# Cross attention in f32r parts, the conv half of a mixer norm inside the projections, and another order at the end of short expert items

### What does this kernel compute?

```python
SEQ, D_MODEL, MEM_LEN, CONV_WIDTH = 1024, 1024, 256, 512    # 8 stick heads of 64, 4 cross heads of 256
def hybrid_mixer(h, w_in, w_conv, g_conv_out, g_sb_out, w_out):
    u, gate_b, gate_c, q, k, v = jnp.split(h @ w_in, splits, axis=-1)
    y_conv = rms_norm(short_gated_conv(u, gate_b, gate_c, w_conv), g_conv_out)   # over 512 channels
    o = stick_breaking_attention(heads(q), heads(k), heads(v)).transpose(0, 2, 1, 3)
    y_sb = rms_norm(o, g_sb_out.reshape(SB_HEADS, SB_HEAD_DIM)).reshape(bsz, S, SB_WIDTH)  # over 64
    return jnp.concatenate([y_conv, y_sb], axis=-1) @ w_out
def memory_cross_attention(h, m, w_xq, w_xkv, w_xo):
    s = jnp.einsum("bqhd,bkhd->bhqk", q, k).astype(jnp.float32) * (XA_HEAD_DIM ** -0.5)
    p = jax.nn.softmax(s, axis=-1).astype(v.dtype)
    return jnp.einsum("bhqk,bkhd->bqhd", p, v).reshape(bsz, S, XA_WIDTH) @ w_xo
def moe_ffn(...):      # softmax over the top 4 of 32 experts, 1024 tokens
    g = jnp.minimum(gu[:, 0::2], 7.0); up = jnp.clip(gu[:, 1::2], -7.0, 7.0)
    return ((up + 1.0) * (g * jax.nn.sigmoid(g * 1.702))) @ w_down[e] + b_down[e]
# x += mixer(norm(x)); x += cross(norm(x), norm(mem)); x += moe(norm(x)); out = norm(x)
```

### Which lines change?

1. Projections: in the units after the conv gates ScalarE squares `k.y` (8 operations), VectorE adds the squares (6), TensorE averages them with two f32 products, ScalarE takes two roots, VectorE two reciprocals and eight scalings, all with `k.k` as scratch. The mixer norms then only split `k.y` into parts and treat the stick half, with Ln and Exp in place of root and reciprocal; `out` has four buffers.
2. Cross attention: queries, keys, values and turned probabilities are split, and both products run as `mm3`. The queries of the last two heads are kept whole and split in loop steps 5 to 13. The reduction gives the negated maximum, and half of the scalings of the probabilities go to ScalarE. The loop's lags grow from 2 and 3 to 3, 5 and 6.
3. Short expert items: the next item's first x parts come ahead of two weight splits, the last activation turn comes right after the first down quarter, and the second down quarter comes after the row turns.

Projections (ScalarE, VectorE, VectorE, TensorE):

```diff
+                    if n == Y_SQUARES:
+                        act.wait_ge(conv_step, 24)
+                        for th in range(2):
+                            for f in range(4):
+                                evacuated(act, index[("b", f, th)])
+                                nc.scalar.activation(squares[th][:, f, :], k.y[:, f, th * N:(th + 1) * N], ACT.Square
+                                                     ).then_inc(squared, 1)
+                    if n == Y_MEANS:
+                        for th in range(2):
+                            act.wait_ge(y_means, th + 1)
+                            nc.scalar.activation(squares[th][:, 1, :], ps[:, th, :], ACT.Sqrt, bias=k.eps[:, 0:1]
+                                                 ).then_inc(y_roots, 1)
...
+                    if n == Y_SCALED:
+                        for th in range(2):
+                            dve.wait_ge(y_roots, th + 1)
+                            nc.vector.reciprocal(squares[th][:, 2, :], squares[th][:, 1, :]).then_inc(y_inv, 1)
+                        for th in range(2):
+                            dve.wait_ge(y_inv, th + 1)
+                            for f in range(4):
+                                here = k.y[:, f, th * N:(th + 1) * N]
+                                nc.vector.scalar_tensor_tensor(out=here, in0=here, scalar=wc[:, 3, f:f + 1],
+                                                               in1=squares[th][:, 2, :], op0=ALU.mult, op1=ALU.mult
+                                                               ).then_inc(y_scaled, 1)
+                        dve.wait_ge(y_scaled, 8)
...
+                    if n == Y_SQUARES:
+                        for th in range(2):
+                            parts_of = squares[th]
+                            for step_, (a, b) in enumerate(((0, 1), (2, 3), (0, 2))):
+                                dve.wait_ge(squared, 4 * th + max(a, b) + 1)
+                                if step_ == 2:
+                                    dve.wait_ge(y_sums, 3 * th + 2)
+                                nc.vector.tensor_tensor(parts_of[:, a, :], parts_of[:, a, :], parts_of[:, b, :], ALU.add
+                                                        ).then_inc(y_sums, 1)
...
+                    if n == Y_MEANS and groups[g - 2][0] == n and groups[g - 3][0] != n:
+                        pe.wait_ge(means_made, 1)
+                        for half in range(2):
+                            pe.wait_ge(y_sums, 3 * half + 3)
+                            nc.tensor.matmul(ps[:, half, :], mean[:, :], squares[half][:, 0, :], start=True, stop=True
+                                             ).then_inc(y_means, 1)
                     if g >= BK:
```

Mixer norms, the new side (ScalarE, TensorE, VectorE):

```diff
+
+                def squares(th):
+                    for f in range(G):
+                        nc.scalar.activation(sq[:, G * th + f, :], k.o[:, f, cols(th)], ACT.Square).then_inc(sq_done, 1)
+
+                def conv_high(th):
+                    for f in range(4):
+                        nc.scalar.copy(k.act_hi[:, f, cols(th)], k.y[:, f, cols(th)]).then_inc(conv_hi, 1)
+
+                def inverses(th):
+                    act.wait_ge(ss_done, G * (th + 1))
+                    nc.scalar.activation(log[:, th, :], ps[0:R, th, :], ACT.Ln, bias=k.eps[0:R, 0:1]
+                                         ).then_inc(log_done, 1)
+                    act.wait_ge(log_done, th + 1)
+                    nc.scalar.activation(inv[:, th, :], log[:, th, :], ACT.Exp, scale=-0.5).then_inc(inv_done, 1)
+
+                squares(0)
                 act.wait_ge(turned, 1)
                 nc.scalar.copy(spread[:, :, :], ps[0:R, 2:2 + G, 0:P]).then_inc(table_done, 1)
+                conv_high(0)
+                inverses(0)
+                squares(1)
+                inverses(1)
+                conv_high(1)
+                for n in range(2 * G):
                     act.wait_ge(out_done, n + 1)
+                    nc.scalar.copy(k.act_hi[:, 4 + n % G, cols(n // G)], out[:, n % 4, :]).then_inc(head_hi, 1)
 
             @block.tensor
             def _(pe):
...
+                def sums(th):
+                    for f in range(G):
+                        pe.wait_ge(sq_done, G * th + f + 1)
+                        nc.tensor.matmul(ps[0:R, th, :], columns(weight, f), sq[:, G * th + f, :], start=(f == 0),
+                                         stop=(f == G - 1)).then_inc(ss_done, 1)
+
+                def spreads(th):
                     pe.wait_ge(inv_done, th + 1)
                     for g in range(G):
                         if th:
+                            pe.wait_ge(out_done, g + 1)
                         nc.tensor.matmul(ps[:, 2 + g, :], spread[:, g, :], inv[:, th, :], start=True, stop=True
                                          ).then_inc(spread_done, 1)
 
+                sums(0)
+                pe.wait_ge(table_done, 1)
+                spreads(0)
+                sums(1)
+                spreads(1)
+
...
+                V = nc.vector
+
+                def conv_low(n):
+                    f, c = n % 4, cols(n // 4)
+                    dve.wait_ge(conv_hi, n + 1)
+                    V.tensor_tensor(k.act_lo[:, f, c], k.y[:, f, c], k.act_hi[:, f, c].bitcast(f32), ALU.subtract
+                                    ).then_inc(conv_lo, 1)
+
+                def scaled(n):
+                    f, th = n % G, n // G
+                    dve.wait_ge(spread_done, n + 1)
+                    if n >= 4:
+                        dve.wait_ge(head_lo, n - 3)
+                    V.scalar_tensor_tensor(out=out[:, n % 4, :], in0=k.o[:, f, cols(th)], scalar=gt[:, f:f + 1],
+                                           in1=ps[:, 2 + f, :], op0=ALU.mult, op1=ALU.mult).then_inc(out_done, 1)
+
+                def head_low(n):
+                    f, c = 4 + n % G, cols(n // G)
+                    dve.wait_ge(head_hi, n + 1)
+                    V.tensor_tensor(k.act_lo[:, f, c], out[:, n % 4, :], k.act_hi[:, f, c].bitcast(f32), ALU.subtract
+                                    ).then_inc(head_lo, 1)
+
+                conv_low(0)
+                conv_low(1)
+                conv_low(2)
+                conv_low(3)
+                dve.wait_ge(g_in, 16)
+                for n in range(4):
+                    scaled(n)
+                for n in range(4):
+                    conv_low(4 + n)
+                for n in range(4):
+                    head_low(n)
+                    scaled(4 + n)
+                for n in range(4, 8):
+                    head_low(n)
 
 
```

Cross attention, the new side:

```diff
+        TURN, PV, OUT = 3, 5, 6
...
                     for m in range(4):
                         g = 4 * n + m
                         act.wait_ge(mm_done, g + 1)
+                        if n < DIRECT:
+                            nc.scalar.activation(q_hi[:, 2 * n + m // 2, group_cols(m)], ps[:, g % BK, :], ACT.Copy,
+                                                 scale=scale).then_inc(q_hi_done, 1)
+                        else:
+                            if n == 3 and m == 0:
+                                act.wait_ge(mk_lo_done, 1)
+                            nc.scalar.activation(kept[n - DIRECT][:, m // 2, group_cols(m)], ps[:, g % BK, :], ACT.Copy,
+                                                 scale=scale).then_inc(q_kept, 1)
                     if n + SL < 4:
                         k.ring.hi(act, first_unit + n + SL, w_hi[:, n % SL, :])
+                    elif n == 2:
+                        nc.scalar.copy(mk_hi, k.mk[:, :, :]).then_inc(mk_hi_done, 1)
+                for i in range(NSX + OUT):
                     if i < NSX:
+                        act.wait_ge(max_done, i + 1)
                         if i >= 4:
                             act.wait_ge(turned, i - 3)
+                        nc.scalar.activation(p[:, i % 4, :], ps[:, 4 + i % 2, 0:MEM], ACT.Exp,
+                                             bias=st[:, 0, i:i + 1], accum_out=st[:, 1, i:i + 1]
                                              ).then_inc(exp_done, 1)
+                    n = i - 1
+                    if 0 <= n < NSX and n % 2 == 0:
+                        act.wait_ge(inv_done, n + 1)
+                        nc.scalar.activation(p[:, n % 4, :], p[:, n % 4, :], ACT.Copy, scale=st[:, 2, n:n + 1]
+                                             ).then_inc(p_act, 1)
+                    if 1 <= i < 3:
+                        nc.scalar.copy(mv_hi[:, i - 1, :], k.mv[:, i - 1, :]).then_inc(mv_hi_done, 1)
+                    n = i - TURN
                     if 0 <= n < NSX:
                         act.wait_ge(turned, n + 1)
+                        if n >= 8:
+                            act.wait_ge(o_done, 2 * (n // 4 - 1))
+                        nc.scalar.copy(pt_part(pt_hi, n), turned_bank(n)).then_inc(pt_hi_done, 1)
+                    if 5 <= i < 13:
+                        j = i - 5
+                        src, (hi, lo) = kept_part(j)
+                        if j == 0:
```

(162 more changed lines are left out.)

108 lines of the change are left out of this document (31 added, 77 removed).

### Where does the old version spend its time?

How to read it: one execution, slowest core, us unless ns; L and a number is a source line. 1 busy time by engine, 2 the same in 40 slices (tenths; PEclk the granted TensorE clock), 3 DMA queues, 4 the chain that set the end, 5 groups by cost and what they waited for, 6 DMA issues and landing times. The chain is left out here.

```text
span 2668.2 us, 40362 instructions
## 1 busy us (share of the span) xinstructions
PE 2474.8 (93%) x13454; PEld 2091.5 (78%) x13455; DVE 1780.5 (67%) x2499; ACT 1518.6 (57%) x2042; POOL 318.0 (12%) x321
## 2 busy tenths in 40 slices
PE   7999979987899895999999999999999999999993
PEld 7888955536786684889888897899799899978782
DVE  6241178865304426888788887977978877879794
ACT  6201178863214312676766766766766766667674
POOL 0000033420000001021110201011011111010100
PEclk9999989998899995999999999999999999999996
DMA  8311100004210233898988989987988888899994
GB/s 268 111 48 48 32 1 1 1 1 166 86 41 0 90 111 106 290 313 254 308 267 296 313 253 303 314 264 234 349 276 259 277 284 264 253 295 320 296 319 169
DMA packets 362884, 525.48 MB, mean 197 GB/s; under 512 B 13633, under 2 KB 306498, under 8 KB 362274
## 3 DMA queue, kind: packets, MB, share of 16 engines
q1 hardware_dynamic: 351634, 485.56, 54.8%
q0 software_dynamic: 11184, 39.07, 6.2%
HBM read 485.39 MB, written 39.19 MB: 197 GB/s over the span
## 5 line engine op out<-in xcount | busy, mean ns | idle before, releaser
L1518 ACT CAST first_w_hi<-w_raw 128x2048 fp32r<-128x2048 f32 x256 | 518.4, 2048 | 51.1 <-PE ps L1929 51.1
L1891 PE MATMUL ps<-e_x_parts,first_w_hi 128*128 128x320 f32 x1824 | 477.6, 349 | 0.0
L1891 PEld LDWEIGHTS ps<-e_x_parts,first_w_hi 128*128 128x128 f32 x1824 | 343.6, 188 | 0.4
L1524 DVE TENSOR_TENSOR first_w_lo<-w_raw,first_w_hi 128x2048 fp32r<-128x2048 f32 x130 | 296.9, 2284 | 0.0
L1524 DVE TENSOR_TENSOR e_more_lo<-w_raw,first_w_hi 128x2048 fp32r<-128x2048 f32 x130 | 296.7, 2283 | 0.0
L1524 DVE TENSOR_TENSOR e_more_lo<-e_more_raw,e_more_hi 128x2048 fp32r<-128x2048 f32 x129 | 294.3, 2282 | 0.0
L1889 PE MATMUL ps<-e_x_parts,first_w_lo 128*128 128x160 f32 x1216 | 286.9, 236 | 1.2 <-DVE e_x_parts L1554 1.2
L1889 PE MATMUL ps<-e_x_parts,e_more_lo 128*128 128x160 f32 x1216 | 287.5, 236 | 0.0
L1518 ACT CAST e_more_hi<-e_more_raw 128x2048 fp32r<-128x2048 f32 x130 | 255.5, 1976 | 56.2 <-PE ps L1929 52.9
L1889 PEld LDWEIGHTS ps<-e_x_parts,first_w_lo 128*128 128x128 f32 x1216 | 234.0, 192 | 3.3 <-issue 1.8
L1889 PEld LDWEIGHTS ps<-e_x_parts,e_more_lo 128*128 128x128 f32 x1216 | 231.7, 191 | 0.0
(11 more groups left out here) (325 smaller groups left out, 5591.5 us busy)
## 6 DMA issues: line engine op xcount, KB each, us to landing
w_raw<-in_w_gate_up_dram SPq DMA_DIRECT2D x196, 1024.0 KB, 5.8
e_more_raw<-in_w_gate_up_dram SPq DMA_DIRECT2D x66, 1024.0 KB, 5.3
w_raw<-in_w_down_dram SPq DMA_DIRECT2D x64, 1024.0 KB, 6.1
e_more_raw<-in_w_down_dram SPq DMA_DIRECT2D x64, 1024.0 KB, 7.1
w_raw<-in_w_in_dram SPq DMA_DIRECT2D x12, 1024.0 KB, 5.2
w_raw<-in_w_xkv_dram SPq DMA_DIRECT2D x8, 1024.0 KB, 9.2
mix_y<-in_x_dram SPq DMA_DIRECT2D x8, 512.0 KB, 6.7
w_raw<-in_w_out_dram SPq DMA_DIRECT2D x4, 1024.0 KB, 5.0
```

The costliest lines, as they stand in the source:

```text
L1518: nc.scalar.copy(dst, src).then_inc(hi_done, 1)
L1524: nc.vector.tensor_tensor(dst, src, hi.bitcast(f32), ALU.subtract).then_inc(lo_done, 1)
L1891: last = nc.tensor.matmul(bank, w_hi[s][:, tile], xp[:, kk, :], start=False, stop=(kk == KT - 1), skip_group_check=True)
```

### What were the times without the change?

| | us |
|---|---|
| measured time, median of 3 | 2670.39 |
| profiled execution, its own time | 2669.98 |
| its span | 2668.2 |
| TensorE busy, matmul | 2474.8 (93%) |
| VectorE busy | 1780.5 (67%) |
| ScalarE busy | 1518.6 (57%) |
| mixer norms, first square to the last low part | 572.40 to 616.94 |
| cross attention after its query projection | 818.76 to 893.9 |

### Did it help?

The edit saved 0.75% of the run time.

The changed kernel takes 2649.74 us (median of 4 runs, 2647.71 to 2655.36) against 2670.19 us before; the ratio is 0.9925, with a 95% interval of 0.9908 to 0.9943. It is 20.5 us faster. The forecast was 2632 us, with a range of 2618 to 2648.

The account below looks back on a forecast made before the run. TensorE was taken to bound the kernel where the change acts, except in the mixer norms, where it mostly waits for ScalarE and VectorE. Norms -16, projections +2, cross attention -8 and short items -16 sum to -38: 2632 us, range 2618 to 2648.

Parts of the forecast that it names:

- the cross attention's size and sign: Cross attention loop: f32r products save TensorE time, splits load VectorE and ScalarE; a step at 1.85 us, minus 8 over 32.
- a loop bound by its chain: Cross loop: extra splits could make it chain-bound, 2.6 us a step, plus 16; slower overall had chance 0.02.
- the experts' term: Short expert items: new order puts 2.7 us of down product between producers and users, minus 16 us.
- f32r products against f32 products: Cross attention, 512 columns: an f32 pair product costs 0.88 us against three f32r matmuls at 0.22 us each.
- Norm stage: Mixer norms: half the squares and sums, two slow reciprocals and eight scalings dropped, from 44.5 us, minus 16.
- the estimate of 28 us: Mixer norms: length of the new stage's chain of squares, sums, Ln and Exp, spreads, scale, high and low steps.
- Projections: Projections: conv half's work falls where ScalarE and VectorE are mostly idle; TensorE gains only two f32 products, plus 2 us.
- Short items: Short expert items: 13 hold TensorE 1.3 us before a down quarter and about half a microsecond before the row turns; minus 16.
- the doubt: Short expert items: VectorE has about as much work as TensorE, so some of the 24 us may return.

### Why was the prediction wrong?

**The main cause of the measured outcome.** The kernel got 20.5 us faster because shorter expert items and the smaller norm stage gained (23.7 us and 14.6 us, each measured alone) and the cross attention took part of it back: with the old cross attention put back into the changed kernel it takes 2636.2 us, 13.6 us less than the 2649.7 us of the change. It costs because ScalarE and VectorE wait for each other in the order in which its loop has them: with two operations moved, and none taken out, the changed kernel takes 2634.2 us.

**The step that failed: the cross attention's size and sign.** The forecast set a step of the cross loop at 1.85 us and took 8 us off for 32 steps. The loop took 2.7 us a step (86.2 us for 32, its two ends included), and the stretch from the query projection to the next residual grew by 10.2 us. The forecast rightly had TensorE's work fall (18.9 us busy in 20 before, 16.0 after), and rightly saw that it stops being the limit. It then took the busy time of ScalarE and VectorE per step, about 1.75 us, as if both engines ran side by side. They were less busy than that (48.0 and 50.1 us in 32 steps, 1.5 and 1.6 us each), and a step still took longer, for they do not run side by side. In VectorE's order the next maximum stands behind a low part that waits for ScalarE's cast of the same step, which waits for this step's maximum. Also, the output's parts were moved to the step after the block of values products and had a step of 3.4 us there. At full clock a unit of four steps so takes 9.20 us, 0.3 us more than before the change. Two more costs had no term in the forecast. TensorE's clock fell to half level four times in the loop, in an estimate 5 to 6 us. And the loop's two ends grew by 4.8 us. The forecast did name a loop bound by its chain, at 2.6 us a step, as what would turn the result, and set it aside. It also had 2.1 us for a step before the change, where a unit of 8.95 us makes 2.24.

**How much of the miss that is.** In the trace the kernel gained 22.3 us where 38 was forecast. The cross attention missed by 18.2 us, the norm stage and the projections by 1.6, and the experts' term and the stages that the change does not touch gave 4 us more than their terms. That 2632 and 18.2 add up to nearly the 2649.7 us measured is luck, for the other parts cancel.

**What shows it.** Moving only the low part one step later made plain steps of 1.1 and 1.4 us out of 1.65 and 2.05 but left the kernel at 2648.1 us. Moving only the output parts one step earlier gave 2643.9 us. Both together gave 2634.2 us, with every operation of the changed kernel still there. The loop fell from 86.2 to 71.5 us, below the 74.0 us of the kernel before. Compared where the clock was full, a unit of four steps went from 9.20 us to 7.61, and was 8.94 before the change: the order had spent all that the f32r products save, and the half clock and the longer ends came on top. On the whole kernel that saving is not shown: 2634.2 us with both edits and 2636.2 us with the old cross attention lie within each other's spread.

**f32r products against f32 products: right.** One f32 product of 512 columns costs two records of 0.44 us, and one f32r matmul of the same size 0.22 us. The Trainium skill, FP8 and Floating Point Precision, TensorE Precision Notes, says that true FP32 takes four passes through the array; the trace agrees, with 0.88 against 0.22 us.

**Norm stage: right within 1.1 us.** Minus 16 was forecast for the stage and minus 14.9 measured (44.5 to 29.6 us from first square to last low part). The largest wait left in it is that of ScalarE's second logarithm, 6.95 us, for the second half's sums, which TensorE began only behind the first half's spreading products. Which part of the estimate of 28 us was short is open.

**Projections: right.** Plus 2 forecast, plus 2.5 measured, though the same point moved by 1.8 us between two traces whose code is the same up to it. VectorE's 6.6 us of reciprocals and eight scalings fit under the matmuls, and TensorE had no gap in that stretch.

**Short items: right in mechanism, and the doubt was only partly needed.** The forecast had 24 us of waits and expected 8 to come back through VectorE. A short item fell from 39.75 to 37.96 us (all but the first), which over 13 items is 23.3 us, and the new order alone in the kernel before gained 23.7. A wait of only 0.3 us a short item came back, at the start of the item behind it, and not the 8 us that the forecast gave to VectorE. In the changed kernel the expert stage gained 16.9 us. There TensorE stood still once for 3.2 us at the end of the first item, and the clock fell behind it. These come only in the four kernels with the new cross attention, so I count them to its price. That the stage came out at 16.9, next to the 16 of the forecast, is luck: another loss stood in for the one that was expected.

**Outside the sum.** From the start of the second residual to the first expert rows the trace gained 3.4 us with code that the change does not touch. In all eight traces that stretch, up to the table load ahead of the expert rows, takes 164.7 to 169.2 us, so such a shift lies within its scatter.

### What carries over to other kernels?

The busy time of two engines gives the time of a step only if neither waits for the other inside it. In a loop written in software-pipelined order, write down for each engine what stands in front of the instruction that releases the next step; here that was a subtraction that waited for the other engine's cast. When a lag is changed, ask which long pieces lay on top of each other before. Output parts that ran under a block of products, in one step of 5.4 us with it, took a step of 3.4 us of their own once they came later. And test lags together: one edit gained 1.6 us and the other 5.8, both together 15.5. Compare the steps where the granted clock is the same, too: here one and the same step took 2.10 us at full clock and 3.4 to 3.6 us where the clock had fallen.

### What did the runs show of the hardware?

What a change in one stage costs may show far behind it. All four kernels with the new cross attention have 40 instruction loads where the other four have 39, and each has one standstill of TensorE of 3.2 to 3.6 us where the first long item hands over to the first short one, that is where the loop first takes its other branch. The others have none there. The wait as the trace of the kernel with the later low part names it (from 1066 to 1170 us), and the loads of the kernel with the old cross attention:

```profile
PE ps L102 <- issue: 3.5, 1, 3.5
```

```profile
q8 instruction: 39, 0.64, 0.1%
```

The Trainium skill, Runtime: NRT & Kernel Launch, Instruction fetch mechanics, says that a taken branch whose target is not held on the engine has to wait for its fetch. The traces fit that, with one load more and 3.2 to 3.6 us. But the other four kernels take the same branch without a standstill, and no run only moves the code, so the link to the fetch is argued and not shown.

The granted clock of TensorE dropped to 1.2 GHz for short stretches inside the changed cross loop, after waits of up to 2.6 us that came back in every unit: 0.83, 0.91 and 0.91 in the three windows of 20 us from 826 us on. With the reordered loop, whose TensorE was 17.3 to 18.0 us busy in 20 from 826 us on, it stayed at 2.4 GHz from 806 to 866 us and then fell once as the loop ran out. In the kernel before, whose TensorE was 18.6 to 19.0 us busy in 20 there, it never fell in the loop.
